# Expert blocks of 32 rows on four column quarters, in place of 64 rows on two halves, with three weight buffers

## The chip, the cores and the metric

The kernel runs on one core of one Trainium2 chip. The metric is the device time of one execution in microseconds (us); the time of a kernel is the median of its runs.

## The reference

The program is one layer of a streaming encoder for two request groups, 2,048 prompt tokens and 32 sample tokens of width 1,024, all in float32. A modulation, an input projection, a gated delta rule, a stick-breaking attention and an output projection come first. The change lies in the last part, a mixture of experts. For each of the 2,080 tokens a router picks the best of 4 groups and then the best two of the 8 experts in it, and

```python
top_p, top_i = lax.top_k(jax.nn.softmax(logit_e, axis=-1), TOP_K)
eid = (grp[:, None] * EXPERTS_PER_GROUP + top_i).reshape(m)
...
return (jax.nn.silu(xb @ w_gate[e]) * (xb @ w_up[e])) @ w_down[e]
```

The gate and up matrices are 1024 x 512, the down matrix 512 x 1024: 6 MB for an expert, and there are 32. Each token's two results are weighted and added, normalised, gated and added to the residual stream.

The reference's routing of its own inputs gives the experts 56, 67, 97, 141, 171, 88, 114, 46, 206, 191, 66, 111, 191, 193, 188, 150, 51, 97, 38, 69, 16, 11, 24, 44, 266, 315, 96, 159, 263, 384, 119 and 132 rows, 4,160 in all. In blocks of 64 with at least one for an expert that makes 81 blocks; in blocks of 32 with at least two, 149.

## The kernel before

The program is a row of stages, each a block of five instruction streams (SyncE, GpSimd, TensorE, ScalarE, VectorE) that wait for each other's semaphores; one stage begins when the one before has ended. The part of the change is `routing` (L1956), `experts` (L2137) and the setup in `build`.

*Routing.* VectorE finds each token's experts, counts the rows of each expert, turns counts into blocks of `ROWS_E` = 64 rows (L2059 compares each count with every multiple of 64, L2060 adds the results up) and gives every assignment a row of its own. GpSimd writes the token numbers into a table in DRAM with 34 scatters (L2100). Meanwhile SyncE loads the weights of experts 0 and 1 into the two weight buffers.

*Experts.* For every block b the streams do this:

- GpSimd gathers the block's token rows from `h2_d` into `x` (L2200) as soon as VectorE has written the index column. Two index entries name one token: partitions 0 to 63 take the left halves of the rows (512 elements, 2 KB), 64 to 127 the right halves. There is one `x` and one index column.
- TensorE transposes x in four pieces (`turn_rows`, L2209), VectorE copies them to `xT` (`take_x`, L2313).
- TensorE multiplies. The stationary operand is xT, 64 tokens wide; the moving operand is the weight. The 128 columns of the array are used as two tiles of 64 (`tile_position`, L2216): one tile makes the left half of the output's columns, the other the right half. Gate takes 16 matmuls of 256 columns, up 32 of 128 (L2215), down 8 of 512 columns (L2227). In the trace each float32 matmul leaves two records.
- ScalarE takes silu of gate (L2272), VectorE multiplies it with up (`gate`, L2325, in two halves), TensorE transposes that (`turn_h`, L2222, twice), ScalarE copies the transposes to `hT` (L2279), and after the down product it copies y (L2286) and stores it with two DMAs (L2292).
- SyncE reloads a weight buffer (L2127, L2134) when the expert that used it has been multiplied: gate and up after its last up product, down after its last down product.

TensorE's order within a block is gate, up, first transpose of h, transposes of x(b+1), down in two parts with the second transpose of h between them. VectorE's is the two gate halves, `take_x(b+1)`, and the index column of block b+2 (`name_rows`, L2316); so the gather of b+2 is issued in the middle of block b:

```python
def body(b):
    gate(b, 0)
    gate(b, 1)
    take_x(b + 1)
    name_rows(b + 2)
```

Of the kernel before, what the change touches and what calls it, by code (L numbers as in the profile page):

```python
# [57 lines left out]
def build(nc, ins, outs):  # L58
# [18 lines left out]
    with ExitStack() as life:  # L77
# [28 lines left out]
        g.ROWS_E = 64  # L106
        g.BLOCKS = 2 * g.TOK // g.ROWS_E + g.EXPERTS
# [31 lines left out]
        with ExitStack() as until_combine:  # L139

            F = ins["w_gate"].shape[3]
            g.expert_w = [g.sb("e_wg", [P, 2, g.KT, F], at=until_combine), g.sb("e_wu", [P, 2, g.KT, F], at=until_combine),
                          g.sb("e_wd", [P, 2, F // P, g.D], at=until_combine)]
            g.s_expert = [g.sem("e_wg0"), g.sem("e_wg1")], [g.sem("e_wd0"), g.sem("e_wd1")]
            routing(nc, g)
            experts(nc, g)
# [1809 lines left out]
def routing(nc, g):  # L1956
# [12 lines left out]
    with ExitStack() as life:  # L1969
# [32 lines left out]
        with nc.Block() as block:  # L2002
            @block.sync
            def _(sp):

                for e in range(2):
                    load_in(g, sp, e, e)
                    load_down(g, sp, e, e)

            @block.vector  # L2010
            def _(dve):
# [49 lines left out]
                L(V.tensor_scalar(blocks[:], blocks[:], 1.0, None, ALU.max))  # L2061
# [60 lines left out]
def load_in(g, sp, e, buf):  # L2122

    wg, wu, wd = g.expert_w
    s_wg, s_wd = g.s_expert
    for w, src in ((wg, "w_gate"), (wu, "w_up")):
        sp.dma_start(w[:, buf], g.ins[src][0, bass.ds(e, 1)].rearrange("a (k p) f -> p (a k) f", p=P)).then_inc(s_wg[buf], 16)  # L2127


def load_down(g, sp, e, buf):  # L2130

    wg, wu, wd = g.expert_w
    s_wg, s_wd = g.s_expert
    sp.dma_start(wd[:, buf], g.ins["w_down"][0, bass.ds(e, 1)].rearrange("a (k p) d -> p (a k) d", p=P)).then_inc(s_wd[buf], 16)  # L2134


def experts(nc, g):  # L2137
# [8 lines left out]
    HF, HD, HK, HFT = F // 2, D // 2, KT // 2, FT // 2  # L2146
# [3 lines left out]
    s_xt, s_gate, s_up, s_ht, s_down = (g.sem("e_" + n) for n in ("xt", "gate", "up", "ht", "down"))  # L2150
    s_silu, s_h, s_hTs, s_xe, s_ye = (g.sem("e_" + n) for n in ("silu", "h", "hTs", "xe", "ye"))
    s_names = g.sem("e_names")
    with ExitStack() as life:
        wg, wu, wd = g.expert_w
        table = g.sb("e_table", [P, g.COLS], I32, at=life)
        half = g.sb("e_half", [P, 1], at=life)
        names = g.sb("e_names_", [P, g.COLS], U32, at=life)
        idx = g.sb("e_idx_", [P, 1], U32, at=life)
        x = g.sb("e_x_", [P, HD], at=life)
        xT = g.sb("e_xT", [P, HK, 2, RB], at=life)  # L2160
        sg = g.sb("e_sg", [P, HF], at=life)
        h = g.sb("e_h_", [P, HF], at=life)
        hT = g.sb("e_hT", [P, HFT, 2, RB], at=life)
        y = g.sb("e_y_", [P, HD], at=life)
        p_x = g.psum("e_px", [P, HK, P], at=life)
        p_g = g.psum("e_pg", [P, 512], at=life)
        p_u = [g.psum(f"e_pu{i}", [P, 512], at=life) for i in range(HFT)]
        p_h = [g.psum(f"e_ph{i}", [P, 512], at=life) for i in range(HFT)]
        p_y = g.psum("e_py", [P, HD], at=life)

        def bound(eng, e):
            return eng.value_load(g.bounds[0:1, bass.ds(e, 1)], min_val=e if isinstance(e, int) else 0, max_val=g.BLOCKS)

        with nc.Block() as block:
            @block.sync
            def _(sp):
                for i in range(2):
                    sp.dma_start(table[i * RB:(i + 1) * RB, :], g.token_d).then_inc(s_tab, 16)

                with sp.Fori(1, E // 2) as pair:  # L2180
                    for buf in range(2):

                        over = bound(sp, pair * 2 + buf - 1)
                        sp.wait_ge(s_up, over * 2)
                        load_in(g, sp, pair * 2 + buf, buf)
                        sp.wait_ge(s_down, over)
                        load_down(g, sp, pair * 2 + buf, buf)

            @block.gpsimd
            def _(pool):  # L2190

                nc.gpsimd.memset(half[:], 0.0).then_inc(s_names, 1)
                pool.wait_ge(s_names, 1)
                nc.gpsimd.affine_select(out=half[:], in_=half[:], compare_op=ALU.is_gt, fill=1.0,
                                        base=RB, pattern=[[0, 1]], channel_multiplier=-1).then_inc(s_names, 1)
                with pool.Fori(0, bound(pool, E) + 1) as b:
# [3 lines left out]
                    nc.gpsimd.indirect_dma_start(out=x[:], out_offset=None, in_=g.h2_d.rearrange("t (a n) -> (t a) n", a=2),  # L2200
# [3 lines left out]
            def _(pe):  # L2204
                def turn_rows(b):

                    pe.wait_ge(s_x, b * 16 + 16)
                    for j in range(HK):
                        tr = nc.tensor.transpose(p_x[:, j, :], x[:, j * P:(j + 1) * P], g.ident[:])  # L2209
                    tr.then_inc(s_xt, 1)  # L2210

                def product(out, lhs, w, col, n, start, stop):

                    for c in range(2):
                        mm = nc.tensor.matmul(out[c * RB:(c + 1) * RB, 0:n], lhs, w[:, c * HF + col:c * HF + col + n],  # L2215
                                              start=start, stop=stop, tile_position=(0, c * RB))  # L2216
                    return mm

                def turn_h(b, i):

                    pe.wait_ge(s_h, b * 2 + i + 1)
                    nc.tensor.transpose(p_h[i][:, 0:P], h[:, i * P:(i + 1) * P], g.ident[:]).then_inc(s_ht, 1)  # L2222

                def down(b, buf, f):

                    for c in range(2):
                        mm = nc.tensor.matmul(p_y[c * RB:(c + 1) * RB, :], hT[:, f % HFT, f // HFT, :],  # L2227
                                              wd[:, buf, f, c * HD:(c + 1) * HD], start=(f == 0), stop=(f == FT - 1),
                                              tile_position=(0, c * RB))
                    return mm  # L2230

                def multiply(load, buf, b):

                    pe.wait_ge(s_wg[buf], load * 32 + 32)
                    pe.wait_ge(s_xe, b + 1)
                    for k in range(KT):
                        mm = product(p_g, xT[:, k % HK, k // HK, :], wg[:, buf, k], 0, HF, k == 0, k == KT - 1)
                    mm.then_inc(s_gate, 1)
                    for i in range(HFT):
                        for k in range(KT):  # L2240
                            mm = product(p_u[i], xT[:, k % HK, k // HK, :], wu[:, buf, k], i * P, P, k == 0, k == KT - 1)
                        mm.then_inc(s_up, 1)
                    turn_h(b, 0)
                    turn_rows(b + 1)
                    pe.wait_ge(s_wd[buf], load * 16 + 16)
                    pe.wait_ge(s_hTs, b * 2 + 1)
                    pe.wait_ge(s_ye, b + 1)
                    down(b, buf, 0)
                    turn_h(b, 1)
                    down(b, buf, 2)  # L2250
                    pe.wait_ge(s_hTs, b * 2 + 2)
                    down(b, buf, 1)
                    down(b, buf, 3).then_inc(s_down, 1)

                def expert(load, buf, first, last):

                    with pe.Fori(first, last) as b:
                        multiply(load, buf, b)

                turn_rows(0)  # L2260
                with pe.Fori(0, E // 2) as pair:
                    for buf in range(2):
                        expert(pair, buf, bound(pe, pair * 2 + buf), bound(pe, pair * 2 + buf + 1))

            @block.scalar
            def _(act):
                def squash(b):

                    act.wait_ge(s_gate, b + 1)
                    if not (isinstance(b, int) and b == 0):  # L2270
                        act.wait_ge(s_h, b * 2)
                    nc.scalar.activation(sg[:], p_g[:, 0:HF], ACT.Silu).then_inc(s_silu, 1)  # L2272

                def take_h(b, i):

                    act.wait_ge(s_ht, b * 2 + i + 1)
                    if not (isinstance(b, int) and b == 0):
                        act.wait_ge(s_down, b)
                    nc.scalar.copy(hT[:, i].rearrange("p a n -> p (a n)"), p_h[i][:, 0:P]).then_inc(s_hTs, 1)  # L2279

                def take_y(b):

                    act.wait_ge(s_down, b + 1)
                    if not (isinstance(b, int) and b == 0):
                        act.wait_ge(s_y, b * 32)
                    nc.scalar.copy(y[:], p_y[:]).then_inc(s_ye, 1)  # L2286

                def store(b):

                    act.wait_ge(s_ye, b + 2)  # L2290
                    for c in range(2):
                        act.dma_start(g.y_d[bass.ds(b * RB, RB), c * HD:(c + 1) * HD], y[c * RB:(c + 1) * RB, :]).then_inc(s_y, 16)  # L2292

                def body(b):
                    squash(b)
                    take_h(b, 0)
                    take_h(b, 1)
                    take_y(b)
                    store(b)

                act.sem_inc(s_ye, 1)
                body(0)
                with act.Fori(1, bound(act, E)) as b:
                    body(b)

                act.wait_ge(s_y, bound(act, E) * 32)
# [3 lines left out]
            def _(dve):  # L2310
                def take_x(b):
                    dve.wait_ge(s_xt, b + 1)
                    nc.vector.tensor_copy(xT[:].rearrange("p j a n -> p (j a n)"), p_x[:].rearrange("p j n -> p (j n)")).then_inc(s_xe, 1)  # L2313
# [233 lines left out]
```

## Time and profile before

| | |
|---|---|
| median of 3 runs | 4147.31 us (4139.68 to 4152.99) |
| the profiled execution: its own time | 4150.26 us |
| its span, first to last instruction | 4148.5 us |
| granted TensorE clock, mean over the span | 0.909 |
| TensorE busy | 3557.3 us, 86% of the span |
| VectorE, ScalarE, GpSimd busy | 38%, 21%, 19% |
| DMA traffic | 470.76 MB, mean 113 GB/s |
| weight loads of gate, up and down | 32 each, 2048 KB |

Busy times are unions of an engine's instructions; matmuls are pipelined, so a busy TensorE need not be at its peak. The granted clock is a share of full speed: 1.00 is 2.4 GHz, and 0.5 is 1.2 GHz. The DMA share is the mean of the core's 16 DMA engines. A gather's time to landing counts from the start of GpSimd's instruction, 0.94 us of which GpSimd itself is busy. In the lists of waits the engine named on the right is what came last.

### The profile page before, as it was taken

Reading aid. Unit: us, or ns where it says so; the run is one execution under the profiler, and the core shown is the slowest. Engines: PE = TensorE matmul, PEld = TensorE weight load, DVE = VectorE, ACT = ScalarE, POOL = GpSimd, SP = SyncE. Lnnn points to the kernel's source line nnn. Section 1 sums busy time; section 2 is a strip of 40 time slices with the busy share of each in tenths; the row PEclk is TensorE's granted clock in tenths of the full one; section 3 lists DMA queues with packets and bytes.
Section 4 is the critical chain, followed back from the end, with each engine's and each line's share of the span. In section 5 each row is a group of like instructions: output and inputs, shape, how many; then the busy total and the mean of one; then the engine's idle time right before and its main releaser. Section 6 shows DMA issues by size and latency. Waiting matters only on the chain. (4 is left out here: it accounts for less than half of the span.)

```text
span 4148.5 us, 66354 instructions
## 1 busy us (share of the span) xinstructions
PE 3557.3 (86%) x23227; PEld 2461.3 (59%) x23228; DVE 1572.6 (38%) x2781; ACT 876.1 (21%) x1731; POOL 807.1 (19%) x743
## 2 busy tenths in 40 slices
PE   5799999999968888867888989899469999999970
PEld 1554444444457778757888888555246666556640
DVE  0121121213046655657888888423401111111116
ACT  0021111111011111113444545322101111111111
POOL 0000000000033333324544444100120000000014
PEclk8689998989979999978999999999679999999995
DMA  7311111100112122210000002133447675975448
GB/s 273 137 37 41 56 40 56 40 38 38 44 55 99 66 99 99 82 53 21 15 10 10 5 10 85 44 121 116 172 167 260 242 283 198 396 261 187 146 136 303
DMA packets 228012, 470.76 MB, mean 113 GB/s; under 512 B 22092, under 2 KB 64740, under 8 KB 226932
## 3 DMA queue, kind: packets, MB, share of 16 engines
q1 hardware_dynamic: 169720, 331.01, 22.6%
q10 hardware_dynamic: 45856, 100.48, 6.6%
q0 software_dynamic: 12384, 38.59, 2.8%
q8 instruction: 31, 0.51, 0.0%
q14 instruction: 21, 0.17, 0.0%
HBM read 354.81 MB, written 115.21 MB: 113 GB/s over the span
## 5 line engine op out<-in xcount | busy, mean ns | idle before, releaser
L549 PE MATMUL p_pm<-hT,w_in 128*128 128x512 f32 (+1 forms) x1600 | 627.7, 560 | 8.4 <-ACT hT L444 5.4
L549 PEld LDWEIGHTS p_pm<-hT,w_in 128*128 128x128 f32 x1600 | 314.6, 221 | 319.7 <-issue 316.3
L1593 DVE TENSOR_TENSOR_SCAN a_prod<-a_keep,a_carry 128x516 f32<-128x516 f32 (+1 forms) x276 | 423.6, 1535 | 35.7 <-issue 29.3
L1681 POOL TENSOR_TENSOR a_A<-a_prod,a_beta 128x512 f32<-128x512 f32 (+1 forms) x276 | 344.5, 1252 | 423.9 <-DVE a_prod L1593 322.0
L1449 PE MATMUL a_z<-keysT,a_QZ 128*128 (+2 forms) x2208 | 334.1, 299 | 41.9 <-DVE a_QZ L1640 40.2
L2325 DVE TENSOR_TENSOR e_h_<-e_sg,e_pu 128x128 f32<-128x128 f32 x162 | 46.6, 288 | 830.7 <-PE e_pu L2215 830.7
L1449 PEld LDWEIGHTS a_z<-keysT,a_QZ 128*128 128x128 f32 (+1 forms) x2208 | 293.0, 206 | 47.0 <-issue 28.8
L2215 PE MATMUL e_pg<-e_wg,e_xT 128*64 128x256 f32 x2592 | 302.7, 387 | 16.8 <-DMA e_wu<-in_w_up 14.2
L2227 PE MATMUL e_py<-e_wd,e_hT 128*64 128x512 f32 x1296 | 313.8, 603 | 0.0
L2215 PE MATMUL e_pu<-e_wu,e_xT 128*64 128x128 f32 x5184 | 296.8, 273 | 0.0
L2215 PEld LDWEIGHTS e_pu<-e_wu,e_xT 128*64 128x64 f32 x5184 | 288.7, 137 | 11.5
L1481 PE MATMUL a_acc<-values,a_AT 128*128 (+2 forms) x2208 | 293.6, 279 | 0.0
L1481 PEld LDWEIGHTS a_acc<-values,a_AT 128*128 128x128 f32 (+1 forms) x2208 | 286.1, 202 | 0.5 <-issue 0.2
L2215 PEld LDWEIGHTS e_pg<-e_wg,e_xT 128*64 128x64 f32 x2592 | 189.5, 140 | 153.3 <-issue 72.6
L2200 POOL DMA_INDIRECT e_x_<-h_d,e_idx_ x82 | 77.5, 945 | 892.0 <-DVE e_idx_ L2316 892.0
L1794 PE MATMUL x_po_<-w_out,x_mT 128*128 128x512 f32 (+1 forms) x544 | 244.2, 603 | 7.7 <-ACT x_mT L1837 7.7
L1470 PE MATMUL a_tr<-ident,a_A 128*128 128x128 f32 (+1 forms) x1104 | 186.8, 295 | 69.1 <-POOL a_A L1681 67.8
L560 PE MATMUL p_pm<-w_in,hT 128*128 128x512 f32 (+1 forms) x544 | 236.9, 596 | 0.0
L188 POOL MEMSET minus_half<- 128x8 f32 x1 | 0.1, 104 | 1138.5 <-POOLq L384 1138.5
L1538 ACT ACTIVATE a_keep<-a_z 128x512 f32<-128x512 f32 (+1 forms) x242 | 144.4, 597 | 234.0 <-PE a_z L1449 233.9
L1470 PEld LDWEIGHTS a_tr<-ident,a_A 128*128 128x128 f32 (+1 forms) x1104 | 128.7, 149 | 91.4 <-POOL a_A L1681 57.8
L560 PEld LDWEIGHTS p_pm<-w_in,hT 128*128 128x128 f32 (+1 forms) x544 | 100.7, 186 | 131.8 <-issue 131.7
(316 smaller groups left out, 4395.2 us busy)
## 6 DMA issues: line engine op xcount, KB each, us to landing
e_wg<-in_w_gate SPq DMA_DIRECT2D x32, 2048.0 KB, 10.0
e_wu<-in_w_up SPq DMA_DIRECT2D x32, 2048.0 KB, 15.5
e_wd<-in_w_down SPq DMA_DIRECT2D x32, 2048.0 KB, 17.3
w_ada<-in_w_ada SPq DMA_DIRECT2D x12, 2048.0 KB, 15.3
y_d<-d_zero SPq DMA_DIRECT2D x16, 1536.0 KB
y_d<-e_y_ ACTq DMA_DIRECT2D x162, 128.0 KB, 4.4
w_in<-in_w_in ACTq DMA_DIRECT2D x8, 1796.0 KB, 9.0
conv_d<-conv_out ACTq DMA_DIRECT2D x48, 256.0 KB, 2.0
```

The costliest lines, as they stand in the source:

```text
L549: mm = nc.tensor.matmul(p_mm[j % BANKS][:, 0:n], w[:, k, col:col + P], hT[:, k, 0:n], start=(k == 0), stop=(k == KT - 1))
L560: mm = nc.tensor.matmul(p_mm[k2 % BANKS][0:rows, :], hT[:, k, t * P:t * P + rows], w[:, k, col:col + g.ROWS], start=(k == 0), stop=(k == K ...
L1449: mm = nc.tensor.matmul(Z[a][0:n, h, :], QZ[b][:, head, 0:n], KT[:, head // 2, bass.ds(key * P, P)], start=True, stop=True)
L1470: tr = nc.tensor.transpose(TR[a][:, h, 0:n], A[a][0:n, h, :], g.ident[0:n, 0:n])
L1481: mm = nc.tensor.matmul(acc[b][0:n, head, :], AT[a][:, h, 0:n], V[:, bass.ds(block(i), 1), head * DD:(head + 1) * DD].rearrange("p a n -> ...
L1538: nc.scalar.activation(keep[a][0:n, :, 0:P], src[0:n], ACT.Sigmoid, scale=-SCALE).then_inc(s_keep[a], 1)
L1593: nc.vector.tensor_tensor_scan(flat(prod[a], n), flat(keep[a], n), flat(carry[a], n), 0.0, ALU.mult, ALU.add).then_inc(s_scan[a], 1)
L1681: G_.tensor_tensor(A[a][0:n], prod[a][0:n, :, 1:P + 1], beta[a][0:n], ALU.mult).then_inc(s_a[a], 1)
L1794: mm = nc.tensor.matmul(p_o[0:n, c * 512:(c + 1) * 512], mT[:, k, 0:n], w[:, k, c * 512:(c + 1) * 512], start=(k == 0), stop=(k == KT - 1))
L2200: nc.gpsimd.indirect_dma_start(out=x[:], out_offset=None, in_=g.h2_d.rearrange("t (a n) -> (t a) n", a=2), in_offset=bass.IndirectOffsetOn ...
L2215: mm = nc.tensor.matmul(out[c * RB:(c + 1) * RB, 0:n], lhs, w[:, c * HF + col:c * HF + col + n], start=start, stop=stop, tile_position=(0, ...
L2227: mm = nc.tensor.matmul(p_y[c * RB:(c + 1) * RB, :], hT[:, f % HFT, f // HFT, :], wd[:, buf, f, c * HD:(c + 1) * HD], start=(f == 0), stop ...
```

## The change

Blocks have 32 rows, and an expert has at least two of them. The array is used as four column tiles of 32: each makes a quarter of the output's columns. Gate and up lie side by side in one weight tile `wgu`, and one matmul streams 128 columns of each into one bank of PSUM: 32 matmuls of 256 columns a block, and 16 of 256 for down. A block's token rows are gathered as 128 quarter rows of 1 KB; there are two transposes of x and one of h. The product with silu is done in one piece. The down product of block b-1 is issued after gate-up of block b and the transposes of x(b+1). ScalarE stores y with one DMA. There are three weight buffers, and the expert loop is written as experts 0 and 1 and then ten rounds of three; an expert's first block stands apart from its loop.

```diff
-        g.ROWS_E = 64
-        g.BLOCKS = 2 * g.TOK // g.ROWS_E + g.EXPERTS
+        g.ROWS_E = 32
+        g.EXPERT_BUFS = 3
+        g.BLOCKS = 2 * g.TOK // g.ROWS_E + 2 * g.EXPERTS
...
-                for e in range(2):
+                for e in range(g.EXPERT_BUFS):
                     load_in(g, sp, e, e)
                     load_down(g, sp, e, e)
...
-                L(V.tensor_scalar(blocks[:], blocks[:], 1.0, None, ALU.max))
+                L(V.tensor_scalar(blocks[:], blocks[:], 2.0, None, ALU.max))
...
+    TILES = P // RB
+    QD, QF, HK = D // TILES, F // TILES, KT // TILES
+    BUFS = g.EXPERT_BUFS
...
+                def reload(e, buf):
+                    over = bound(sp, e - BUFS + 1)
+                    sp.wait_ge(s_gu, over)
+                    load_in(g, sp, e, buf)
+                    sp.wait_ge(s_down, over)
+                    load_down(g, sp, e, buf)
...
-                    nc.gpsimd.indirect_dma_start(out=x[:], out_offset=None, in_=g.h2_d.rearrange("t (a n) -> (t a) n", a=2),
+                    nc.gpsimd.indirect_dma_start(out=x[:], out_offset=None, in_=g.h2_d.rearrange("t (a n) -> (t a) n", a=TILES),
...
+                def gate_up(b, buf):
+
                     pe.wait_ge(s_xe, b + 1)
+                    if not (isinstance(b, int) and b == 0):
+                        pe.wait_ge(s_h, b)
                     for k in range(KT):
+                        for c in range(TILES):
+                            mm = nc.tensor.matmul(p_gu[c * RB:(c + 1) * RB, 0:2 * QF].rearrange("p (a n) -> p a n", a=2),
+                                                  xT[:, k % HK, k // HK, :], wgu[:, buf, k, :, c * QF:(c + 1) * QF],
+                                                  start=(k == 0), stop=(k == KT - 1), tile_position=(0, c * RB))
+                    mm.then_inc(s_gu, 1)
+
+                def down(b, buf):
+
+                    pe.wait_ge(s_hTs, b + 1)
+                    pe.wait_ge(s_ye, b + 1)
+                    for f in range(FT):
+                        for c in range(TILES):
+                            mm = nc.tensor.matmul(p_y[c * RB:(c + 1) * RB, 0:QD], hT[:, f, :], wd[:, buf, f, c * QD:(c + 1) * QD],
+                                                  start=(f == 0), stop=(f == FT - 1), tile_position=(0, c * RB))
+                    mm.then_inc(s_down, 1)
...
+                def block_of(b, buf, before, down_load):
+
+                    gate_up(b, buf)
                     turn_rows(b + 1)
...
+                        down(b - 1, before)
+                    turn_h(b)
...
+                def take_y(b, through):
+
+
+                    act.wait_ge(s_down, through)
+                    act.wait_ge(s_y, through * 16)
+                    nc.scalar.copy(y[:], p_y[:, 0:QD]).then_inc(s_ye, 1)
+                    act.wait_ge(s_ye, through + 1)
+                    act.dma_start(g.y_d[bass.ds(b * RB, RB), :].rearrange("r (c n) -> c r n", c=TILES), y[:]).then_inc(s_y, 16)
...
+                with act.Fori(2, bound(act, E)) as b:
                     squash(b)
+                    take_y(b - 1, b)
+                    take_h(b)
...
                 def body(b):
-                    gate(b, 0)
-                    gate(b, 1)
                     take_x(b + 1)
                     name_rows(b + 2)
+                    gate(b)
```

Two places show the order. On TensorE, one block of the expert loop before (e_pg, e_pu and e_py are the banks of gate, up and down, e_px and e_ph those of the transposes of x and h):

```order
L2215 MATMUL e_pg<-e_wg,e_xT 64x256 x16
L2215 MATMUL e_pu<-e_wu,e_xT 64x128 x32
L2221 ISA
L2222 MATMUL e_ph<-ident,e_h_ 128x128
L2207 ISA
L2209 MATMUL e_px<-ident,e_x_ 128x128 x4
L2245 ISA
L2227 MATMUL e_py<-e_wd,e_hT 64x512 x2
L2221 REGISTER_ALU
L2222 MATMUL e_ph<-ident,e_h_ 128x128
L2227 MATMUL e_py<-e_wd,e_hT 64x512 x6
```

and now (line numbers are those of the changed kernel, e_pgu is the bank of gate and up):

```order
L2227 MATMUL e_pgu<-e_wgu,e_xT 32x256 x32
L2215 ISA
L2217 MATMUL e_px<-ident,e_x_ 128x128 x2
L2238 MATMUL e_py<-e_wd,e_hT 32x256 x16
L2245 MATMUL e_ph<-ident,e_h_ 128x128
```

The transposes of x(b+1) stand right behind the products of gate and up, and the down product in front of the transpose of h is that of the block before.

On VectorE, the loop over blocks before:

```order
L2321 ISA
L2325 TENSOR_TENSOR e_h_<-e_sg,e_pu 128x128
L2321 REGISTER_ALU
L2325 TENSOR_TENSOR e_h_<-e_sg,e_pu 128x128
L2312 REGISTER_ALU
L2313 COPY e_xT<-e_px 128x512
L2316 ISA
L2316 COPY e_idx_<-e_names_ 128x1
```

and now:

```order
L2327 REGISTER_ALU
L2328 COPY e_xT<-e_px 128x256
L2331 ISA
L2331 COPY e_idx_<-e_names_ 128x1
L2338 TENSOR_TENSOR e_h_<-e_sg,e_pgu 128x128
```

The copy of x and the index column stand ahead of the product with up, of which one is left.

## Rows read from the trace of the kernel before

**Rows 1.** Busy time by stretch of the expert stage; columns as in the first line.

```profile
core 0: us, PE busy (x) PEld busy (x) DVE busy (x) ACT busy (x) POOL busy (x), PEclk, DMA share, GB/s
3140.00:3240.00 100.00, 99.68 (x983) 62.80 (x981) 10.85 (x34) 12.84 (x34) 8.50 (x9) 1.00 0.80 291
3600.00:3670.00 70.00, 55.63 (x492) 33.71 (x490) 5.31 (x16) 6.58 (x17) 3.90 (x5) 0.90 1.04 396
```

**Rows 2.** Timeline of one block of 64 rows: start, duration, engine, instructions, idle before.

```profile
3303.06 0.33 PE L2222 MATMUL e_ph<-ident,e_h_ 128*128 128x128 f32 x1
3303.86 0.69 DVE L2313 COPY e_xT<-e_px 128x512 f32<-128x512 f32 x1 [0.40 <-PE e_px L2209]
3304.47 0.14 DVE L2316 COPY e_idx_<-e_names_ 128x1 uint32 x1
3305.42 0.94 POOL L2200 DMA_INDIRECT e_x_<-h_d,e_idx_  x1 [10.73 <-DVE e_idx_ L2316]
3307.68 3.62 PE L2215 MATMUL e_pg<-e_wg,e_xT 128*64 128x256 f32 x32
3311.14 3.66 PE L2215 MATMUL e_pu<-e_wu,e_xT 128*64 128x128 f32 x64
3314.73 0.33 PE L2222 MATMUL e_ph<-ident,e_h_ 128*128 128x128 f32 x1
3314.90 0.60 PE L2209 MATMUL e_px<-ident,e_x_ 128*128 128x128 f32 x4
```

**Rows 3.** Groups by line: engine, names, shape, count | busy us, mean ns | idle.

```profile
L2286 ACT COPY e_y_<-e_py 128x512 f32<-128x512 f32 x81 | 47.4, 585 | 206.3 <-PE e_py L2227 206.3
```

**Rows 4.** Timeline, first gate and up product and last down product of the stage.

```profile
3046.80 6.41 PE L2215 MATMUL e_pg<-e_wg,e_xT 128*64 128x256 f32 x32 [1.08 <-DVE e_xT L2313]
3053.04 3.66 PE L2215 MATMUL e_pu<-e_wu,e_xT 128*64 128x128 f32 x64
...
4017.43 2.80 PE L2227 MATMUL e_py<-e_wd,e_hT 128*64 128x512 f32 x12
```

**Rows 5.** All 82 gathers of token rows (tile e_x_), time to landing.

```profile
DMA to landing us min/median/max: 3.2/6.2/7.1
```

**Rows 6.** Landing of the gather issued at 3305.42, no weight load under way.

```profile
DMA to landing us min/median/max: 3.4/3.4/3.4
```

**Rows 7.** Landing of the gathers issued at 3317.09 and at 3329.04, a load under way.

```profile
DMA to landing us min/median/max: 6.7/6.7/6.7
DMA to landing us min/median/max: 6.3/6.3/6.3
```

**Rows 8.** DMA issues of the stage: median us to landing in the last column.

```profile
e_wd<-in_w_down SPq DMA_DIRECT2D x32, 2048.0 KB, 17.3
token_d<-r_token,slot POOLq DMA_INDIRECT x34, 2.1
```

**Rows 9.** Timeline of SyncE's queue: issues of one expert's load.

```profile
3314.99 0.38 SPq L2127 DMA_DIRECT2D e_wg<-in_w_gate  x1
3319.57 1.89 SPq L2134 DMA_DIRECT2D e_wd<-in_w_down  x1
```

**Rows 10.** Another load's down matrix: its issue and its landing.

```profile
3239.59 5.84 SPq L2134 DMA_DIRECT2D e_wd<-in_w_down  x1
DMA to landing us min/median/max: 21.2/21.2/21.2
```

**Rows 11.** Landing of the gather issued at 3258.73.

```profile
DMA to landing us min/median/max: 3.3/3.3/3.3
```

**Rows 12.** Waits in the expert stage: who <- for whom: us, times, longest.

```profile
PE e_pg L2215 <- DMA e_wu<-in_w_up: 14.2, 3, 6.5
```

**Rows 13.** Routing's count of blocks, by line.

```profile
L2059 DVE TENSOR_TENSOR r_over<-r_counts,r_ib 128x1056 f32<-128x1056 f32 x1 | 1.3, 1258 | 0.0
```

**Rows 14.** An earlier stage, 2000 to 2100: busy time and clock, as in rows 1.

```profile
2000.00:2100.00 100.00, 84.17 (x674) 81.60 (x674) 83.25 (x109) 48.49 (x90) 51.11 (x37) 0.93 0.03 10
```

**Rows 15.** Stores of y while a load is under way, issued at 3320.40.

```profile
DMA to landing us min/median/max: 6.0/6.2/6.4
```

More of the change, by code:

```diff
@@ L2149, in experts @@
     s_idx, s_started, s_x, s_y = g.sem("e_idx"), g.sem("e_started"), g.sem("e_x"), g.sem("e_y")
-    s_xt, s_gate, s_up, s_ht, s_down = (g.sem("e_" + n) for n in ("xt", "gate", "up", "ht", "down"))
+    s_xt, s_gu, s_ht, s_down = (g.sem("e_" + n) for n in ("xt", "gu", "ht", "down"))
     s_silu, s_h, s_hTs, s_xe, s_ye = (g.sem("e_" + n) for n in ("silu", "h", "hTs", "xe", "ye"))
@@ L2176, in _ @@
             def _(sp):
-                for i in range(2):
+                for i in range(TILES):
                     sp.dma_start(table[i * RB:(i + 1) * RB, :], g.token_d).then_inc(s_tab, 16)
[L2180 to L2187, printed above, removed]
+                def reload(e, buf):
[4 more added lines that the diff above has]
+                    load_down(g, sp, e, buf)
+                for e in (3, 4):
+                    reload(e, e % BUFS)
+                with sp.Fori(1, ROUNDS) as r:
+                    for i in range(BUFS):
+                        reload(r * BUFS + (2 + i), (2 + i) % BUFS)
             @block.gpsimd
             def _(pool):
[L2192 to L2195, printed above, removed]
+                nc.gpsimd.iota(quarter_i[:], pattern=[[0, 1]], base=0, channel_multiplier=1).then_inc(s_names, 1)
                 with pool.Fori(0, bound(pool, E) + 1) as b:
@@ L2208, in turn_rows @@
                     for j in range(HK):
-                        tr = nc.tensor.transpose(p_x[:, j, :], x[:, j * P:(j + 1) * P], g.ident[:])
+                        tr = nc.tensor.transpose(p_x[:, j * P:(j + 1) * P], x[:, j * P:(j + 1) * P], g.ident[:])
                     tr.then_inc(s_xt, 1)
[L2212 to L2230, printed above, removed]
@@ new lines, in turn_h @@
+                def turn_h(b):
+                    pe.wait_ge(s_h, b + 1)
+                    nc.tensor.transpose(p_h[:, 0:P], h[:], g.ident[:]).then_inc(s_ht, 1)
+                def block_of(b, buf, before, down_load):
+                    gate_up(b, buf)
+                    turn_rows(b + 1)
+                    if before is not None:
+                        if down_load is not None:
+                            pe.wait_ge(s_wd[before], down_load)
+                        down(b - 1, before)
+                    turn_h(b)
@@ new lines, in expert @@
+                def expert(e, buf, load, load_before):
+                    first, last = bound(pe, e), bound(pe, e + 1)
+                    pe.wait_ge(s_wg[buf], load * 2)
+                    block_of(first, buf, (buf - 1) % BUFS, load_before)
+                    with pe.Fori(first + 1, last) as b:
+                        block_of(b, buf, buf, load)
+                turn_rows(0)
+                pe.wait_ge(s_wg[0], 32)
+                block_of(0, 0, None, None)
+                with pe.Fori(1, bound(pe, 1)) as b:
+                    block_of(b, 0, 0, 16)
@@ L2265, in _ @@
+                expert(1, 1, 16, 16)
+                with pe.Fori(0, ROUNDS) as r:
+                    expert(r * BUFS + 2, 2, r * 16 + 16, r * 16 + 16)
+                    expert(r * BUFS + 3, 0, r * 16 + 32, r * 16 + 16)
+                    expert(r * BUFS + 4, 1, r * 16 + 32, r * 16 + 32)
+                pe.wait_ge(s_wd[(E - 1) % BUFS], ((E - 1) // BUFS + 1) * 16)
+                down(bound(pe, E) - 1, (E - 1) % BUFS)
             @block.scalar
@@ L2267, in squash @@
                 def squash(b):
-                    act.wait_ge(s_gate, b + 1)
+                    act.wait_ge(s_gu, b + 1)
                     if not (isinstance(b, int) and b == 0):
[L2271 to L2276, printed above, removed]
+                        act.wait_ge(s_h, b)
+                    nc.scalar.activation(sg[:], p_gu[:, 0:QF], ACT.Silu).then_inc(s_silu, 1)
@@ L2278, in take_h @@
                         act.wait_ge(s_down, b)
[L2279 to L2292, printed above, removed]
@@ L2294, in body @@
-                def body(b):
-                    squash(b)
[L2296 to L2306, printed above, removed]
+                    nc.scalar.copy(hT[:].rearrange("p a n -> p (a n)"), p_h[:, 0:P]).then_inc(s_hTs, 1)
+                act.sem_inc(s_ye, 1)
@@ L2307, in _ @@
+                act.sem_inc(s_y, 16)
+                squash(0)
+                take_h(0)
+                squash(1)
+                take_y(0, 1)
+                take_h(1)
+                with act.Fori(2, bound(act, E)) as b:
+                    squash(b)
+                    take_y(b - 1, b)
+                    take_h(b)
+                last = bound(act, E)
+                take_y(last - 1, last)
+                act.wait_ge(s_y, last * 16 + 16)
                 act.sem_inc(s_stored, 1)
```

91 lines of the change are left out of this document (37 added, 54 removed).

## The prediction

> **What bounds the kernel now.** I read the stretches first: in the expert stage TensorE is busy 99.7 of 100 us at the full granted clock of 1.00 (the 2.4 GHz level), and the DMA engines moved 291 GB/s beside it; only where experts of one block follow each other does TensorE fall to 55.6 of 70 us, at 396 GB/s [rows 1]. The reader is to see that this stage ends when TensorE's own work ends. Next the timeline of one block: 11.67 us from transpose to transpose (3303.06 to 3314.73), of which the gate product takes 3.46 and the up product 3.59 [rows 2]. The remaining 4.62 hold the down product and six transposes. Gate's 32 records run two side by side, so 16 steps of 0.216 us; down's 16 records of twice as many columns are 8 steps of 0.43, 3.44 in all, and 1.18 is left for the transposes.
>
> 81 blocks ran [rows 3]. The stage lasted from 3046.80 to 4020.23, 973.4 us [rows 4]. 81 x 11.67 is 945.3; 2.8 went into the first gate product (6.24 against 3.46), 14.2 into three waits for weights [rows 12], and the rest, 11.1, lies at the changes of expert.
>
> Last, what hides behind those 11.67 us: the gather of the next rows. Its chain is a ring: transposes of x(b+1), copy to xT, index copy, gather b+2, transposes of x(b+2). Gathers land after 3.2 to 7.1 us, median 6.2 [rows 5]: 3.4 with no load under way [rows 6], 6.7 while gate and up load, 6.3 while down loads [rows 7]. By the median more than half of the 82 are of the slow sorts. With about 2 us of engine work in the ring, it needs at most 9 us of the 11.67, so nobody waits today.
>
> **The change, part by part.**
>
> *Number of blocks.* The counts in the reference's routing give 149 blocks of 32 rows (two at least for an expert) where 81 of 64 ran: 4,768 rows instead of 5,184.
>
> *TensorE per block.* Gate and up become 64 records of 256 columns. If four run side by side as two do now, that is 16 steps of 0.216, 3.46 us. It starts a record every 0.054 us; the up product already starts 64 in 3.59, one per 0.056 [rows 2], so the issue rate is shown, four tiles at once are not. Down becomes 32 records of 256 columns, 8 steps, 1.73. Three transposes in place of six cost between 0.59 (half) and 1.18 (if switching costs all): I take 0.8, nearer to the half because their number is what falls. Sum 5.99 us, and 149 x 5.99 = 892.5.
>
> *Waits on products.* Down of block b-1 now stands between gate-up of b and the transpose of h(b). Silu and the product with up hide behind its 1.73 us, as they hide behind other products now. DVE does take_x and the index before the gate, so h(b) waits for the gather of b+1 too; TensorE waits for that gather first in any case.
>
> *Third buffer.* It takes away the 14.2 us of rows 12: a load then has two experts' time to land. SyncE waits longer for nothing that matters.
>
> *Edges.* First product at the lower clock 2.8 again; expert changes 6, about half of 11.1, since the outer loop returns 10 times for 15; the last block's h copy and down, now alone at the end, 2.2. Stage without any wait for gathers: 892.5 + 2.8 + 6 + 2.2 = 903.5, against 973.4: 69.9 less. Routing counts over twice as many bounds: 1.26 us more on one line [rows 13] and by estimate as much in the reduction behind it, 2.5 more, on the chain of VectorE. Third load before the stage, four table copies, the quarter index: hidden behind the 34 scatters or under 0.5; if that cover were gone the load would cost its 16 us once. Net so far: 67 less.
>
> *The ring of gathers, now against 5.99 us.* Two transposes 0.4 and the copy of 256 columns 0.42 (a little over half of 0.60 and 0.69), then 0.06 to the end of the index copy, then 0.81 until GpSimd starts (3304.61 to 3305.42) [rows 2]: 1.7 before the gather. So a gather up to 4.3 us costs nothing. Without a load: 2 KB rows took 3.4, 4-byte scatters 2.1 [rows 8]; for 1 KB rows I take 2.75, hidden. With a load: the load adds 2.9 to 3.3 us, and halving the rows saves half of 1.3. Bounds are 5.0 (no bytes, 2.1 + 2.9) and 6.7 (nothing saved); I take 5.75, near the 6.3 of rows 7, for the wait looks like a fixed one and only the bytes fall. Each such block then takes 1.7 + 5.75 = 7.45 and TensorE waits 1.46.
>
> The Trainium skill ("DMA: Bandwidth & Descriptors", Queues, rings and completion order) states that a DMA engine drains a whole packet of one queue, some 9 to 17 descriptors, before it serves another. By that rule the wait behind the weights does not shrink with the gather; rows 6 and 7 agree as far as they go, and the sum stays.
>
> *How many.* An expert's load runs from the issue at 3314.99 to 3319.57 + 17.3, 21.9 us [rows 8, 9]. A gather issued 2 us before a load's end was quick (3258.73 against 3239.59 + 21.2) [rows 10, 11], and one that takes 6 us meets little of the load in its last 4.5 us; so I count 17.4 us of each load as slow. 29 loads x 17.4 / 7.45 = 68 slow blocks x 1.46 = 99 us.
>
> Sum: 99 - 67 = 32 us more. The profiled execution took 4150.3 us, 3.0 over the median of 4147.3; against the median I forecast **4179 us**, 0.8% slower: fewer rows, but the ring shows.
>
> **The rivals.**
>
> *Gathers get quick enough.* If the slow gather falls to 4.3 us or less with half the bytes, no wait is left and the time is 4147 - 67 = 4080. For it: half the bytes, and a block leaves TensorE more often ready. Against it: 2.9 us of delay beside 1.3 of bytes. The point from which it decides is 5.2 us: cycle 6.9, wait 0.91 in 73 blocks, 67, no change. At the bound of 5.0 it is 4134.
>
> *Four tiles are not four.* No row shows more than two side by side. At three quarters of the rate a block takes 5.19 / 0.75 + 0.8 = 7.7, 149 x 7.7 = 1150, and the ring is hidden: about 4147 + 190 = 4337. Only two at a time: 11.2 us a block, 4920; then the change does not do what it says. The evenly paired starts in gate and up speak against both.
> The Trainium skill ("TensorE: Matmul & The Clock Gate", Measured speedup vs the span model) gives 2.38 for three column tiles instead of 3. By it an estimate is 5.19 x 3 / 2.38 + 0.8 = 7.3 us a block, 1093 in all, and some 4290 us.
>
> *The clock.* Waits of 1.46 in 7.45 leave TensorE 80% busy during loads. Where it was 84% and 79% busy the granted clock was 0.93 and 0.90 [rows 14, 1], that is 14 to 20% of the time at the 1.2 GHz level. Over 29 x 17.4 = 505 us that is 35 to 50 us lost, part of it inside the waits: up to 4229.
>
> *The stores.* ACT copies y only when the store before has landed. Two stores of 128 KB took 6.0 and 6.4 us during a load [rows 15]; now there is one of them. At 6.4 a round would be about 7.0 with copy and issue, under 7.45: next in line, not first. It could hold the quick-gather case at 4150, less if one store alone lands sooner.
>
> **How the numbers follow.** Forecast 0.43, its own range 4150 (gather 5.3) to 4215 (gather 6.4); quick gathers 0.34, 4080 to 4134; clock on top 0.13; tiles below full rate 0.10. About 0.3%, 12 us, is what a measurement of this kernel can tell from no change; gathers of 5.0 to 5.4 us fall inside it, 0.11, most of it from the forecast's quick end. Faster 0.32, from quick gathers; slower 0.57. The range 4075 to 4290 takes in the quick case and the clock, and leaves out most of the slow tiles.
>
> **What would show it.** Right: gathers at 5.5 to 6 us during loads and TensorE waiting for e_x some 70 times by about 1.5 us; blocks 6.0 apart in quiet stretches; gate-up 3.5 us; no wait for weights. Wrong: waits for e_x near zero (quick gathers), gate-up of 4.5 us or more (tiles), a clock under 0.95 in the stage, or waits before the copy of y.

## The result, and the profile after

The changed kernel took 4265.22 us (median of 4 runs, 4258.71 to 4268.1) beside 4143.51 for the kernel before: a ratio of 1.0288, with a 95% interval of 1.0265 to 1.0311. It is slower by about 120 us, where 32 were forecast. Its profiled execution has a span of 4264.0 us, 115.5 more than that of before. The expert stage holds nearly all of this. First gate-up product and last down product, from the timeline of the changed kernel:

```profile
3049.35 5.70 PE L2227 MATMUL e_pgu<-e_wgu,e_xT 128*32 128x256 f32 x64 [0.61 <-DVE e_xT L2328]
...
4134.96 1.93 PE L2238 MATMUL e_py<-e_wd,e_hT 128*32 128x256 f32 x32 [1.40 <-ACT e_hT L2303]
```

The stage lasts 1087.5 us where it lasted 973.4 [rows 4], 114 more, and begins 2.6 us later. Busy time by stretch, with the columns of [rows 1]:

```profile
3140.00:3240.00 100.00, 87.51 (x1364) 47.79 (x1368) 9.60 (x42) 12.45 (x41) 13.23 (x14) 0.97 0.63 225
3440.00:3540.00 100.00, 90.83 (x1474) 49.37 (x1468) 10.36 (x45) 13.48 (x44) 14.18 (x15) 1.00 0.45 164
3640.00:3740.00 100.00, 77.33 (x1145) 42.98 (x1141) 8.29 (x33) 9.71 (x32) 10.39 (x11) 0.93 0.95 349
```

In these stretches TensorE, busy 99.68 of 100 us before [rows 1], idles 9 to 23 of 100, most where the DMA engines carry most, and there the granted clock falls to 0.93. The timeline shows one undisturbed block and then two of the other kind (start, duration, engine, instructions, idle before):

```profile
3450.73 3.66 PE L2227 MATMUL e_pgu<-e_wgu,e_xT 128*32 128x256 f32 x64
...
3454.32 0.44 PE L2217 MATMUL e_px<-ident,e_x_ 128*128 128x128 f32 x2
...
3454.60 0.37 SPq L2128 DMA_DIRECT2D e_wgu<-in_w_gate  x1
...
3454.69 1.93 PE L2238 MATMUL e_py<-e_wd,e_hT 128*32 128x256 f32 x32
...
3456.18 0.94 POOL L2208 DMA_INDIRECT e_x_<-h_d,e_idx_  x1 [5.14 <-DVE e_idx_ L2331]
3456.55 0.14 PEld L2245 LDWEIGHTS e_ph<-ident,e_h_ 128*128 128x128 f32 x1 [0.41 <-issue]
...
3457.31 0.55 ACTq L2296 DMA_DIRECT2D y_d<-e_y_  x1
...
3457.49 3.66 PE L2227 MATMUL e_pgu<-e_wgu,e_xT 128*32 128x256 f32 x64 [0.61 <-issue]
...
3462.73 0.44 PE L2217 MATMUL e_px<-ident,e_x_ 128*128 128x128 f32 x2 [1.58 <-DMA e_x_<-h_d,e_idx_]
...
3464.59 0.94 POOL L2208 DMA_INDIRECT e_x_<-h_d,e_idx_  x1 [7.46 <-DVE e_idx_ L2331]
...
3466.30 0.37 ACT L2294 COPY e_y_<-e_py 128x256 f32<-128x256 f32 x1 [4.81 <-DMA y_d<-e_y_]
...
3467.49 0.27 ACT L2303 COPY e_hT<-e_ph 128x128 f32<-128x128 f32 x1 [0.83 <-ACT e_y_ L2294]
...
3470.79 0.44 PE L2217 MATMUL e_px<-ident,e_x_ 128*128 128x128 f32 x2 [1.92 <-DMA e_x_<-h_d,e_idx_]
```

Four tiles do run side by side: 64 records in 3.66 us, the time in which the up product alone ran 64 of half as many columns [rows 2]. Between the transposes of x at 3462.73 and 3470.79 lie 8.06 us, not 6: a load was issued at 3454.60, and the gathers issued while it is under way are late. A second thing is late too: the store issued at 3457.31 lets ScalarE write `e_y_` again only at 3466.30, 9.0 us on, and the copy of h for the next down product stands behind that copy on ScalarE. A gather issued before the load (at 3450.09) and one during it (at 3464.59), by their time to landing in the last column:

```profile
e_x_<-h_d,e_idx_ POOLq DMA_INDIRECT x1, 2.8
...
e_x_<-h_d,e_idx_ POOLq DMA_INDIRECT x1, 6.2
```

The waits of the stage (who, for whom: us, times, longest; "issue" is idle time in which the engine waited for nothing that the profile shows):

```profile
ACT e_y_ L2294 <- DMA y_d<-e_y_: 394.9, 71, 8.5
...
PE e_px L2217 <- DMA e_x_<-h_d,e_idx_: 141.2, 49, 66.9
...
PE e_py L2238 <- ACT e_hT L2303: 33.8, 18, 3.1
...
PE e_pgu L2227 <- issue: 21.4, 28, 1.2
```

The longest wait for x, 66.9, is the start of the stage; 74 us in 48 remain. There is no wait for weights: the 14.2 us of [rows 12] are gone. A wait of ScalarE for its store stands first of these; before, all 206.3 us of idle time ahead of that copy were for TensorE's product [rows 3]. The wait for h behind it is TensorE's second.

To size this I took all 149 intervals between transposes of x from the trace. A block without any wait takes 6.08 us; 149 of them make 906, and the intervals sum to 1083, so 177 us are lost. 57 blocks whose transposes came right on the gather's landing (mean 8.01 us) lose 110 of it; 36 other late blocks lose 67, 46 of that in 20 blocks that ran partly at the lower clock. The clock's records show 77 us at the 1.2 GHz level in the stage, where before they showed 21.

### The profile page after: what moved, and what is told of

Its sections match the earlier page's. It is cut to its first block and busy times, and to the rows that moved or that the text cites. A ratio compares the mean times of both kernels' runs of the same rounds, so it can differ in the third digit from the quotient of the medians.

```text
span 4264.0 us, 77581 instructions
## 1 busy us (share of the span) xinstructions
PE 3544.4 (83%) x28418; PEld 2356.7 (55%) x28419; DVE 1569.9 (37%) x2906; ACT 892.2 (21%) x1854; POOL 869.1 (20%) x810
## 5 line engine op out<-in xcount | busy, mean ns | idle before, releaser
L2227 PE MATMUL e_pgu<-e_wgu,e_xT 128*32 128x256 f32 x9536 | 549.6, 382 | 22.0 <-issue 21.4
L2227 PEld LDWEIGHTS e_pgu<-e_wgu,e_xT 128*32 128x32 f32 x9536 | 306.9, 110 | 214.3 <-issue 33.2
L2328 DVE COPY e_xT<-e_px 128x256 f32<-128x256 f32 x150 | 63.7, 425 | 951.3 <-PE e_px L2217 951.3
L2238 PE MATMUL e_py<-e_wd,e_hT 128*32 128x256 f32 x4768 | 317.1, 411 | 41.8 <-ACT e_hT L2303 33.8
L2208 POOL DMA_INDIRECT e_x_<-h_d,e_idx_ x150 | 141.8, 945 | 945.2 <-DVE e_idx_ L2331 935.4
L2238 PEld LDWEIGHTS e_py<-e_wd,e_hT 128*32 128x32 f32 x4768 | 154.5, 116 | 153.6 <-issue 87.5
L2217 PE MATMUL e_px<-ident,e_x_ 128*128 128x128 f32 x300 | 66.3, 303 | 141.3 <-DMA e_x_<-h_d,e_idx_ 141.2
L982 PE MATMUL d_p<-d_T,d_LT 128*128 128x128 f32 (+1 forms) x816 | 131.2, 302 | 52.3 <-DVE d_T L1117 37.0
## 6 DMA issues: line engine op xcount, KB each, us to landing
e_wd<-in_w_down SPq DMA_DIRECT2D x32, 2048.0 KB, 11.1
```

The source lines that it names most:

```text
L2227: mm = nc.tensor.matmul(p_gu[c * RB:(c + 1) * RB, 0:2 * QF].rearrange("p (a n) -> p a n", a=2), xT[:, k % HK, k // HK, :], wgu[:, buf, k, ...
L2238: mm = nc.tensor.matmul(p_y[c * RB:(c + 1) * RB, 0:QD], hT[:, f, :], wd[:, buf, f, c * QD:(c + 1) * QD], start=(f == 0), stop=(f == FT - 1 ...
```

## The experiments

The ratios are against the kernel before, which ran beside each; it took 4143.5 to 4150.3 us in the four sets of runs, so times of different sets compare to some 7 us only, and there the ratios decide. "Lost" is always the sum over 6.08 us a block, as above. The theory of the gathers (A in the expectations) is that the gather's ring bounds the blocks in loads, the theory of the stores (B) that the store's ring is a second bound. The rival to both is that something else in the new stage (the clock, the tiles, the order on the engines) costs the time and the rings only show it.

**The store in four.** One DMA per quarter in place of the one whose outermost dimension is 4:

```diff
...
-act.dma_start(g.y_d[bass.ds(b * RB, RB), :].rearrange("r (c n) -> c r n", c=TILES), y[:]).then_inc(s_y, 16)
+for c in range(TILES):
+    act.dma_start(g.y_d[bass.ds(b * RB, RB), c * QD:(c + 1) * QD], y[c * RB:(c + 1) * RB, :]).then_inc(s_y, 16)
```

> The store of y is issued as four DMAs, one for each column quarter, instead of one whose outermost dimension has length 4. Theory A (the gather ring and the clock alone make the loss): ScalarE's long waits for stores are off the path, the time stays within 10 us of the changed kernel's 4265. Theory B (the store ring is a second bound: a store of 128 pieces of 1 KB takes 8.7 us during a load, and TensorE waits 33.8 us for hT behind it): stores land in about 6 us during loads, the waits for hT go, 20 to 45 us less.

Measured: 4233.87 us, ratio 1.0197 (1.0173 to 1.0221), 31 us less. Its waits:

```profile
PE e_px L2217 <- DMA e_x_<-h_d,e_idx_: 156.2, 52, 67.0
...
PE e_py L2238 <- ACT e_hT L2304: 2.6, 1, 2.6
...
ACT e_y_ L2294 <- DMA y_d<-e_y_: 37.3, 11, 4.9
```

The store's wait falls from 394.9 to 37.3 us and TensorE's wait for h from 33.8 to 2.6; the 36 other late blocks become 17 that lose 22 us instead of 67. The gather's share does not fall: 56 blocks, 122 us where it was 110. So the store's ring is a bound of its own, the second beside the gather's, as theory B had it (20 to 45 us).

**The index first.** VectorE writes the index column as soon as the transposes have read x, ahead of the copy to xT, which shortens the gather's ring:

```diff
-                    take_x(b + 1)
+                    dve.wait_ge(s_xt, b + 2)
                     name_rows(b + 2)
+                    take_x(b + 1)
```

> VectorE writes the index column of block b+2 before it copies the transposes of block b+1, so the ring of gathers is shorter by one copy, 0.42 us, and nothing else changes. If the ring sets the pace in the 57 blocks in which TensorE's transposes start as the gather lands, those blocks shrink from 8.0 to about 7.6 us: 20 to 30 us less. If the stores or something else set their pace, less than 8 us.

Measured: 4269.22 us, ratio 1.0298 (1.0272 to 1.0324): nothing gained, though the edit did what it says. From transposes to GpSimd's start it is now 1.53 us, not 1.85, and the gather-bound blocks lose 82 us instead of 110. What took the gain:

```profile
PE e_py L2238 <- ACT e_hT L2303: 66.0, 34, 3.3
PE e_px L2217 <- DMA e_x_<-h_d,e_idx_: 52.1, 53, 4.7
...
ACT e_y_ L2294 <- DMA y_d<-e_y_: 408.2, 70, 8.6
```

The wait for h doubled, and the other late blocks lose 106 us instead of 67: the store's ring stepped in where the gather's let go.

**Both.** The two edits together.

> Both earlier edits together: the index column ahead of the copy, and y stored by four DMAs. If two rings take turns (gathers, and stores with the hT copy behind them), shortening the first pays only once the second is short: 20 to 30 us less than with four stores alone, about 4207. If the shorter ring of gathers is worth nothing at all, the same as with four stores, 4234.

Measured: 4195.84 us, ratio 1.0113 (1.0094 to 1.0133), 38 less than with the stores alone (35 by the ratios), where 20 to 30 were expected.

```profile
PE e_px L2217 <- DMA e_x_<-h_d,e_idx_: 127.8, 58, 66.9
...
PE e_py L2238 <- ACT e_hT L2304: 2.6, 1, 2.6
```

The edit that gave nothing by itself gives 35 to 38 us once the stores are out of the way: the rings take turns. 62 gather-bound blocks (mean 7.57 us) lose 92, the others 10. Part of the gain is the clock: 16 us of the stage ran at the 1.2 GHz level, where 53 did with the stores alone.

**Light loads.** From expert 3 on, only an eighth of gate and up and a quarter of down are loaded.

```diff
-        sp.dma_start(wgu[:, buf, :, i, :], g.ins[src][0, bass.ds(e, 1)].rearrange("a (k p) f -> p (a k) f", p=P)).then_inc(s_wg[buf], 16)
+        n = 1 if light else g.KT
+        sp.dma_start(wgu[:, buf, 0:n, i, :], g.ins[src][0, bass.ds(e, 1), 0:n * P, :].rearrange("a (k p) f -> p (a k) f", p=P)).then_inc(s_wg[buf], 16)
...
+    n = 1 if light else 4
```

> Experts 3 to 31 load one eighth of gate and up and one quarter of down; the rest of the buffer keeps the weights of an earlier expert, so y is another. If the weight loads cause all of the loss (late gathers, late stores, the clock after the waits), nearly all blocks take 6.1 us: 140 to 177 us less than the changed kernel, 4090 to 4125. If a good part of the late blocks has another cause (expert changes, code of the longer loop), less than 120.

Measured: 4127.57 us, ratio 0.9952 (0.9935 to 0.9968), 138 less than the changed kernel, just short of the 140 expected. What is left of TensorE's waits in the stage:

```profile
PE e_pgu L2229 <- issue: 26.5, 32, 1.2
PE e_px L2219 <- DMA e_x_<-h_d,e_idx_: 3.9, 6, 2.0
PE e_py L2240 <- ACT e_hT L2305: 1.4, 1, 1.4
```

The loads' presence makes both rings late; nothing in the blocks themselves does. The stage lasts 947.1 us, and 37 are lost: 26.5 in 32 idle times ahead of gate-up, about 0.83 us at each change of expert. They differ by the place in the round of three experts:

```profile
3174.62 3.66 PE L2229 MATMUL e_pgu<-e_wgu,e_xT 128*32 128x256 f32 x64 [1.24 <-issue]
...
3193.62 3.66 PE L2229 MATMUL e_pgu<-e_wgu,e_xT 128*32 128x256 f32 x64 [0.67 <-issue]
...
3218.90 1.46 PE L2229 MATMUL e_pgu<-e_wgu,e_xT 128*32 128x256 f32 x21 [0.61 <-issue]
```

The first expert of a round costs some 1.2 us, the two others 0.6 to 0.7. Loading of code, which the expectation named, is not what recurs: the trace's last instruction transfer in the stage begins at 3147.5, in the first round.

**The kernel before with light loads**, the same cut in its loads.

```diff
-                        load_in(g, sp, pair * 2 + buf, buf)
+                        load_in(g, sp, pair * 2 + buf, buf, True)
...
-                        load_down(g, sp, pair * 2 + buf, buf)
+                        load_down(g, sp, pair * 2 + buf, buf, True)
```

> The kernel before with the light loads: experts 2 to 31 load one eighth of gate and up and one quarter of down, so y is another. It shows what loads cost the 64-row blocks. From its trace: 14.2 us of waits for weights and some 5 to 10 us at the lower clock after them, so 4120 to 4130. If 32 rows save their 67 us of TensorE work, this is some 45 us above the limit that the light loads left of the changed kernel; if the two are equal, the smaller blocks save nothing even without loads.

Measured: 4129.03 us, ratio 0.9951 (0.9932 to 0.997), with a stage of 953.5 us. The two light kernels differ by 1.5 us, and not at all by their ratios: blocks of 32 rows save nothing that can be measured even where hardly a transfer is late. The loads cost the kernel before some 20 us and the changed one 138.

**Small loads.** The same weights in 8, 8 and 4 DMAs per matrix (one per 128 rows), for a rival cause of the late gathers: that a gather waits behind a long run of one transfer's descriptors.

```diff
-        sp.dma_start(wgu[:, buf, :, i, :], g.ins[src][0, bass.ds(e, 1)].rearrange("a (k p) f -> p (a k) f", p=P)).then_inc(s_wg[buf], 16)
+        for k in range(g.KT):
+            sp.dma_start(wgu[:, buf, k, i, :], g.ins[src][0, bass.ds(e, 1), k * P:(k + 1) * P, :].rearrange("a p f -> p (a f)")).then_inc(s_wg[buf], 16)
```

> The same bytes of weights in pieces of one k slice: 8 DMAs of 256 KB for gate and for up, 4 of 512 KB for down. If a gather waits behind one long run of descriptors of the weight queue and the run ends with its DMA, its landing during a load falls from 6.2 to 4.0 to 5.0 us and the store's from 8.7 to about 6: 80 to 150 us less. If it waits behind the whole queue or shares bandwidth only, landings stay at 6 us and the time within 15 us of 4265.

Measured: 4274.82 us, ratio 1.0307 (1.029 to 1.0324). Gathers in loads landed after some 5.6 us in place of 6.2, far from the 2.7 of quiet stretches. The gather-bound blocks lose 97 us, the others 82:

```profile
PE e_px L2219 <- DMA e_x_<-h_d,e_idx_: 63.6, 53, 4.2
PE e_py L2240 <- ACT e_hT L2305: 53.4, 26, 5.3
```

So that is a small part of the delay, and what it gives goes to the store's ring again.

**Staged gathers.** The gather lands in a buffer of its own, `xg`; VectorE copies it to `x`, and GpSimd writes the index itself. The next gather then no longer waits for the transposes:

```diff
+                    nc.gpsimd.tensor_copy(idx[:], names[:, bass.ds(b, 1)]).then_inc(s_idx, 1)
...
+                        pool.wait_ge(s_pl, b)
...
-                    nc.gpsimd.indirect_dma_start(out=x[:], out_offset=None, in_=g.h2_d.rearrange("t (a n) -> (t a) n", a=TILES),
+                    nc.gpsimd.indirect_dma_start(out=xg[:], out_offset=None, in_=g.h2_d.rearrange("t (a n) -> (t a) n", a=TILES),
...
+                def place(b):
+                    dve.wait_ge(s_x, b * 16 + 16)
...
+                    nc.vector.tensor_copy(x[:], xg[:]).then_inc(s_pl, 1)
```

With the four stores:

> Gathers land in a second tile xg; VectorE copies it to x when the transposes of the block before are done, and GpSimd writes the index column itself, so the gather of a block runs while the block before it waits in x. Stores are four DMAs. The ring of gathers falls to about 6.9 us in loads with one block of lead. If the two rings are all that the loads cost, the time is near that of the light loads: 4125 to 4150, under the kernel before. If the clock or the bandwidth of the loads holds it back, 4170 or more.

Measured: 4151.57 us, ratio 1.0007 (0.9996 to 1.0017): the loss against the kernel before is gone, though the time does not come under it as was expected, and stays some 23 us above light loads.

```profile
PE e_px L2228 <- DVE e_x_ L2346: 67.4, 1, 67.4
PE e_py L2249 <- issue: 31.0, 37, 2.4
PE e_pgu L2238 <- issue: 22.3, 32, 1.2
...
ACT e_y_ L2305 <- DMA y_d<-e_y_: 237.7, 66, 5.3
```

TensorE's one wait for x is the start of the stage: no block is bound by a gather any more. 63 us are lost in all, and 9 us ran at the lower clock. Staging alone, with the one store:

> The staged gathers alone, y stored by the one DMA. If the store ring (0.4 us copy, 0.2 to its issue, 8.7 us to landing during a load) is a bound of its own, the blocks in loads stay at 8 to 9.5 us and the time above 4215, with TensorE waiting for hT 100 us or more. If gathers were all, 4130 to 4160.

Measured: 4274.12 us, ratio 1.03 (1.0275 to 1.0325): nothing gained.

```profile
PE e_py L2249 <- ACT e_hT L2314: 108.2, 37, 4.4
...
ACT e_y_ L2305 <- DMA y_d<-e_y_: 419.3, 68, 9.3
```

Without any gather-bound block, 187 us are lost with the store's ring alone, 136 of them in blocks partly at the lower clock, so this is the price of the ring together with the clock that falls in its waits. This pair is the clearest of the study: each ring by itself holds the kernel at 4230 to 4275 us, and only relieving both gives the time back.

**The order on ScalarE.** In the staged kernel with four stores, ScalarE takes h before y, so that the four issues (1.8 us) and the wait for the old store no longer stand ahead of the copy of h:

```diff
                     squash(b)
-                    take_y(b - 1, b)
                     take_h(b)
+                    take_y(b - 1, b)
```

> As the staged gathers with four stores, and ScalarE copies hT before it copies and stores y, so that the four issues (1.8 us) and a late store no longer stand ahead of hT. If TensorE's idle time ahead of the down product there (some 27 us more than with light loads) comes from ScalarE's order, it goes: 4120 to 4135, under the kernel before. If it comes from the landing of stores, 4145 to 4155.

Measured: 4146.33 us, ratio 0.9998 (0.9987 to 1.0009), 5 less where 16 to 32 were expected, and with intervals that overlap no difference that can be told from none. ScalarE's wait for the store falls from 237.7 to 104.6 us, but TensorE gains little:

```profile
PE e_pgu L2238 <- issue: 33.1, 43, 2.2
PE e_ph L2256 <- DVE e_h_ L2353: 9.1, 13, 2.1
PE e_py L2249 <- ACT e_y_ L2305: 1.4, 3, 0.7
...
ACT e_y_ L2305 <- DMA y_d<-e_y_: 104.6, 56, 3.6
```

56 us are still lost, 19 more than with light loads. The same edit alone on the changed kernel:

> The changed kernel with nothing but the order of ScalarE changed: hT of block b is copied before y of block b-1 is copied and stored by one DMA. TensorE's 33.8 us of waits for hT go; but the down product also waits for the copy of y, which waits for a store of 8.7 us. If the store ring is the second bound, the wait moves to the copy of y and the time stays above 4245; if only ScalarE's order made it, 20 to 35 us less than 4265.

Measured: 4257.45 us, ratio 1.0264 (1.0244 to 1.0284), 8 less, again with overlapping intervals. TensorE's wait ahead of the down product moved from h to the copy of y:

```profile
PE e_px L2217 <- DMA e_x_<-h_d,e_idx_: 145.3, 54, 67.2
PE e_py L2238 <- ACT e_y_ L2294: 32.7, 19, 3.9
```

It is the store's landing that holds, whichever copy is next to wait.

**All of it**, with the small loads.

> The same with the weights loaded in pieces of one k slice, which shortened gathers in loads from about 6.2 to 5.6 us before. If waits for gathers or stores are still left in loads, 5 to 15 us less than without the pieces; if they are gone, no difference.

Measured: 4140.68 us (12 runs), ratio 0.9986 (0.9974 to 0.9998), 5.7 less than without the pieces, at the low end of what was expected and hardly to be told from no difference. It is the best version found, and ahead of the kernel before by 0.14%, less than the 0.3% that I had called distinguishable. 49 us are lost, 13 above light loads.

## Why the prediction was right and wrong

Right: slower, because the ring of gathers shows during loads, and the time lies inside the range. Wrong: the size, 120 us more where 32 were forecast, above all because the ring of stores was put at nothing. By its steps:

- *Four tiles.* Right: 3.66 us for gate-up, 1.93 for down, and a quiet block of 6.08 against 5.99. The rival of slower tiles fell. The Trainium skill ("TensorE: Matmul & The Clock Gate", Measured speedup vs the span model), by which I had estimated 4290 us, gives its figure for another shape, and the estimate is not borne out here: a quiet block takes 6.08 us, not 7.3. The case of only two tiles at a time was also summed wrongly: with the 67 us saved elsewhere it comes to some 4850, not 4920.
- *Third buffer.* Right: no wait for weights.
- *The ring of gathers.* Right in kind and near in size: 57 blocks for 68, 8.0 us for 7.45 (a ring of 1.85 beside 1.7, a gather of 6.2 beside 5.75), 110 us for 99. "The wait looks like a fixed one" holds more strictly than I took it: halving the bytes saved 0.1 to 0.5 us in loads [rows 7].
- *The stores.* **This is the step that failed**: "At 6.4 a round would be about 7.0 with copy and issue, under 7.45: next in line, not first." I took the landing of two stores of 64 pieces of 2 KB [rows 15] for that of one of 128 pieces of 1 KB. Its last packet ended 8.7 us after the issue (median of 61 stores in loads), and 9.0 passed in the timeline above, so with the copy ahead of it a round takes over 9 us, more than the gather's 8.0: second in my order, but the longer one. It costs about 45 us on top (other late blocks lose 67 us, 22 once the stores are spread), and it hides what any relief of the gathers would bring.
- *The clock.* Priced as a rival, 35 to 50 us for 70 to 100 at the lower level; measured, 77 at the lower level. It was no case of its own but came with the waits: with both rings relieved it is 8 to 22. I should have added it to the sum.
- *Edges.* Changes of expert cost 21.4 us here and 26.5 with light loads where I took 6. They were "about half of 11.1" from the outer loop's returns; the idle time before gate-up comes at every expert, 0.6 to 0.7 us where the outer loop does not return and 1.2 where it does. What the engine does in that time no view shows.

Against the forecast stage of 1002.5 us (903.5 and 99), the measured 1087.5 is 85 more: 13 from blocks of 6.08, 11 from the gather-bound ones, 15 from changes of expert, and what remains, about 46, is the store's ring with the clock that fell in it; the four stores, which took 45 out of the other late blocks, agree.

The gain was mis-sized as well. 67 us net were to be saved where no gather is late; light loads on both sides show 1.5. Of the 69.9 in the stage, 13 went into the longer block, 20 into changes of expert, 5 into waits for gathers and h that are left, and 4 have no place; the kernel before, against which I measured, loses 20 us to loads that its light version does not; and 6 are left, the difference of the two light stages.

Still open is the last 13 to 19 us between the staged kernels and light loads; a second buffer for y, which would tell whether it is the store, was not tried. Why a gather beside a load takes 3.5 us longer is not shown either; the smaller DMAs took only some 0.6 off.

## What to carry to other kernels

Halving a block halves the time in which a fixed latency can hide: list every ring with one buffer (gather, store, load) and set its latency *in loads* against the new block, not its quiet one. When two rings are longer than the block, mending either shows less than it is worth, or nothing, so an edit without effect is no proof that its cost was not there. A transfer whose shape changes gets a new price: do not carry over the landing time of the old shape; here the one whose outermost dimension had shrunk to 4 took 8.7 us in loads where 6.4 had been carried over.

## What the hardware showed

Packets of the stores of y on ScalarE's queue, as read from the trace; medians over the blocks, in us after the (first) issue, and the most packets in flight at one time:

```
kernel and stores of a block     quiet: first, last   in loads: first, last   most at once: quiet, loads
before, 2 of 64 x 2 KB                 1.1, 2.6             4.0, 6.1                17, 12
changed, 1 of 128 x 1 KB               1.2, 3.0             4.1, 8.7                 6, 4
four stores, 4 of 32 x 1 KB            0.9, 2.5             3.6, 6.1                13, 8
```

The wait until the first packet is the same, about 3 us longer in loads, for every shape. The spread behind it is not: with 4 packets at once it takes 4.6 us in loads, with 8 to 12 it takes 2.1 to 2.5. The Trainium skill ("DMA: Bandwidth & Descriptors", Why a DMA increments its semaphore by 16 and not by 1) says that a DMA is dealt to the largest number of engines, up to 16, that divides the slowest dimension of both sides: 4 for this store, 16 for each of the four. The trace agrees: packets at once are fewer, and so are the small packets that end a store. Queue, packets, MB and share of 16 engines in the stage, for one store and for four:

```profile
q10 hardware_dynamic: 19668, 19.53, 5.5%
q10 hardware_dynamic: 28608, 19.57, 6.0%
```

Of these 19,072 are the rows of 1 KB in both. The other 596 and 9,536 are packets of 4 bytes: four for each of 149 stores, sixteen for each of 596. The price beside a bulk load, 2.6 us, is these runs' own; as the edit changed the number of DMAs with their spread, no run shows what one DMA over sixteen engines takes.

The load's delay hardly knows the gather's size: 6.3 to 6.7 us for rows of 2 KB [rows 7], 6.2 for rows of 1 KB, 3.4 and 2.7 without a load.
